# One tile a level behind the other two in a blocked triangular inverse, and one unused half update left out

## The edit

`levels()` now gives steps: in step s tiles 0 and 1 do level s and tile 2 does level s - 1, so tile 2 works in steps 2 to 4. Tile 2's first transpose on TensorE, and the copy of it on ScalarE, move from before level 1 into step 2. In tile 2's level 3, its last, the half update of `d_` is left out with the half-width products that fed it, as was done for level 6 of the other tiles; a counter of updates done (`DONE_AT`) replaces the rule of two per level. The column sums for the layer norm move from between the products of level 1 to the end of step 1, with a wait until tile 2's Gram products have been read. On GpSimd the three causal maskings of `at_`, which came before all level masks, now follow steps 1, 2 and 3.

The diff:

```diff
--- before.py
+++ after.py
@@ -354,14 +354,19 @@
         TILES = range(NT)
 
         def levels():
-            for l in range(1, LEVELS):
-                yield l, [n for n in TILES if n < 2 or l < S_LEVELS]
-
-        LT_AT, k_ = {}, 0
-        for l_, ns_ in levels():
-            for n_ in ns_:
+            for step in range(1, LEVELS):
+                yield step, [(n, step) for n in (0, 1)] + [(2, l) for l in (step - 1,) if 0 < l < S_LEVELS]
+
+        def last_level(n):
+            return LEVELS - 1 if n < 2 else S_LEVELS - 1
+
+        LT_AT, DONE_AT, N_DONE, k_ = {}, {}, 0, 0
+        for step_, items_ in levels():
+            for n_, l_ in items_:
                 k_ += 1
                 LT_AT[l_, n_] = k_
+                N_DONE += 2 if l_ < last_level(n_) else 1
+                DONE_AT[l_, n_] = N_DONE
         N_STEPS = k_
         OUT_BANK = ((0, 4), (5, 6), (0, 4))
         LOGIT_BANK = (5, 6, 0)
@@ -522,20 +527,22 @@
             pool.dma_start(u_state_out, ust[:]).then_inc(s_stq, 16)
 
             pool.wait_ge(s_cst, 32)
-            for n in TILES:
+
+            def causal(n):
                 pool.wait_ge(s_a1d, n + 1)
                 pool.tensor_tensor(tile4(at_, n), tile4(at_, n), mat4("incl_p" if n < 2 else "incl_s"), ALU.mult)\
                     .then_inc(s_causal, 1)
 
-            for l, ns in levels():
-                for n in ns:
+            for step, items in levels():
+                for n, l in items:
                     pool.wait_ge(s_a1d, n + 1)
                     if l == 1:
                         pool.wait_ge(s_e1, n + 1)
                     else:
                         pool.wait_ge(s_x, LT_AT[l - 1, n])
                     pool.tensor_tensor(tile4(lt_, n), tile4(mt_, n), mat4(f"level{l}"), ALU.mult).then_inc(s_lt, 1)
-
+                if step - 1 in TILES:
+                    causal(step - 1)
 
             pool.wait_ge(s_bias, 48)
             pool.wait_ge(s_lt, N_STEPS)
@@ -701,18 +708,23 @@
                        .then_inc(s_vke, 1)
 
 
-            for n in TILES:
+            def start_taken(n):
                 act.wait_ge(s_tr, n + 1)
                 act.activation(flat(d_, n), bank[2 * n], ACT.Copy).then_inc(s_d1, 1)
-            for l, ns in levels():
-                for n in ns:
+
+            start_taken(0)
+            start_taken(1)
+            for step, items in levels():
+                if step == 2:
+                    start_taken(2)
+                for n, l in items:
                     act.wait_ge(s_x, LT_AT[l, n])
                     act.activation(flat(x_, n), bank[2 * n], ACT.Copy).then_inc(s_xs, 1)
-                if l == 2:
+                if step == 2:
                     for c in range(CC):
                         act.wait_ge(s_xc, c + 1)
                         act.activation(lsq3[:, c], cb3[:, c], ACT.Square).then_inc(s_lsq, 1)
-                n = l - 2
+                n = step - 2
                 if 0 <= n < NT:
                     act.wait_ge(s_vk, n + 1)
                     if n == 0:
@@ -721,7 +733,7 @@
                     copy_heads(tile4(vb_, n), bank[6], beta, n)
                     copy_heads(tile4(kbe_, n), bank[7], bec, n)
                     copy_heads(tile4(kd_, n), bank[7], ed, n)
-                elif l == NT + 2:
+                elif step == NT + 2:
                     act.wait_ge(s_ln2, 1)
                     act.wait_ge(s_stq, 32)
                     act.activation(lroot, bank[6][:, 0:T], ACT.Sqrt, bias=epst[:, 1:2], scale=1.0 / (CC * P))\
@@ -1061,22 +1073,20 @@
                 link(dve.tensor_tensor(tile4(e_, n), tile4(mt_, n), mat4("level0"), ALU.mult))
                 dve.tensor_tensor(tile4(e_, n), mat4("ident"), tile4(e_, n), ALU.subtract).then_inc(s_e1, 1)
 
-            for l, ns in levels():
-                for n in ns:
+            for step, items in levels():
+                for n, l in items:
                     dve.wait_ge(s_pq, LT_AT[l, n])
-                    if l < LEVELS - 1:
+                    if l < last_level(n):
                         dve.tensor_tensor(halves(flat(d_, n), l, 0), halves(flat(d_, n), l, 0), halves(bank[2 * n], l, 0),
                                           ALU.subtract).then_inc(s_de, 1)
-                    else:
-                        dve.nop().then_inc(s_de, 1)
                     dve.tensor_tensor(halves(flat(e_, n), l, 1), halves(flat(e_, n), l, 1), halves(bank[2 * n + 1], l, 1),
                                       ALU.subtract).then_inc(s_de, 1)
-                if l == 1:
+                if step == 1:
                     dve.wait_ge(s_ln, 1)
                     for c in range(CC):
                         dve.scalar_tensor_tensor(cb3[:, c], bank[6][:, 0:T], -1.0 / (CC * P), cb3[:, c], ALU.mult, ALU.add)\
                            .then_inc(s_xc, 1)
-                if l == NT + 2:
+                if step == NT + 2:
                     dve.wait_ge(s_lroot, 1)
                     dve.wait_ge(s_lsq, CC)
                     link(dve.reciprocal(lroot, lroot))
@@ -1084,7 +1094,7 @@
                         dve.tensor_tensor(cb3[:, c], cb3[:, c], lroot, ALU.mult).then_inc(s_lnd, 1)
 
             for n in (1, 2):
-                dve.wait_ge(s_de, 2 * N_STEPS)
+                dve.wait_ge(s_de, N_DONE)
                 dve.tensor_tensor(tile4(d_, n), qkv3[:, 0:H, n * P:(n + 1) * P], tile4(eg_, n), ALU.mult).then_inc(s_qg, 1)
 
 
@@ -1573,48 +1583,54 @@
                     mm = pe.transpose(bank[7][:, hs], qkv3[:, H + h, tk], mat("ident"))
                 mm.then_inc(s_vk, 1)
 
-            for n in TILES:
+            def turn_start(n):
                 pe.wait_ge(s_e1, max(n + 1, 2))
                 for h in range(H):
                     mm = pe.transpose(bank[2 * n][:, h * P:(h + 1) * P], tile4(e_, n)[:, h], mat("ident"))
                 mm.then_inc(s_tr, 1)
-            for l, ns in levels():
-                for n in ns:
+
+            turn_start(0)
+            turn_start(1)
+            for step, items in levels():
+                if step == 2:
+                    turn_start(2)
+                for n, l in items:
                     if l == 1:
                         pe.wait_ge(s_d1, n + 1)
                     else:
-                        pe.wait_ge(s_de, 2 * LT_AT[l - 1, n])
+                        pe.wait_ge(s_de, DONE_AT[l - 1, n])
                     pe.wait_ge(s_lt, LT_AT[l, n])
                     for h in range(H):
                         mm = pe.matmul(bank[2 * n][:, h * P:(h + 1) * P], tile4(lt_, n)[:, h], tile4(d_, n)[:, h],
                                        start=True, stop=True)
                     mm.then_inc(s_x, 1)
-                if l == 1:
-                    pe.wait_ge(s_dwc, CC)
-                    for c in range(CC):
-                        mm = pe.matmul(bank[6][:, 0:T], mat("ones"), cb3[:, c], start=(c == 0), stop=(c == CC - 1))
-                    mm.then_inc(s_ln, 1)
-                elif l <= NT + 1:
-                    if l == 2:
+                if 2 <= step <= NT + 1:
+                    if step == 2:
                         pe.wait_ge(s_silu, QC)
                         pe.wait_ge(s_xc, CC)
-                    turn_vk(l - 2)
-                elif l == NT + 2:
+                    turn_vk(step - 2)
+                elif step == NT + 2:
                     pe.wait_ge(s_vke, 3 * H * NT)
                     for c in range(CC):
                         mm = pe.matmul(bank[6][:, 0:T], mat("ones"), lsq3[:, c], start=(c == 0), stop=(c == CC - 1))
                     mm.then_inc(s_ln2, 1)
-                for n in ns:
+                for n, l in items:
                     pe.wait_ge(s_xs, LT_AT[l, n])
                     for h in range(H):
                         hs = slice(h * P, (h + 1) * P)
-                        if l < LEVELS - 1:
+                        if l < last_level(n):
                             pe.matmul(halves(bank[2 * n][:, hs], l, 0), tile4(e_, n)[:, h], halves(tile4(x_, n)[:, h], l, 0),
                                       start=True, stop=True)
                         mm = pe.matmul(halves(bank[2 * n + 1][:, hs], l, 1), tile4(x_, n)[:, h],
                                        halves(tile4(e_, n)[:, h], l, 1), start=True, stop=True)
                     mm.then_inc(s_pq, 1)
-            pe.wait_ge(s_de, 2 * N_STEPS)
+                if step == 1:
+                    pe.wait_ge(s_dwc, CC)
+                    pe.wait_ge(s_a1d, NT)
+                    for c in range(CC):
+                        mm = pe.matmul(bank[6][:, 0:T], mat("ones"), cb3[:, c], start=(c == 0), stop=(c == CC - 1))
+                    mm.then_inc(s_ln, 1)
+            pe.wait_ge(s_de, N_DONE)
             pe.wait_ge(s_vke, 3 * H * NT)
             pe.wait_ge(s_state, 16)
 
```

## The computation

```python
def gated_delta_chunked(q, k, v, g, beta, s0, chunk):
    ...
    m = jnp.einsum('nbhik,nbhjk->nbhij', kb, kc) * jnp.where(pos[:, None] > pos[None, :], decay, 0.0)
    lhs = jnp.eye(chunk, dtype=f32) + m
    rhs = jnp.concatenate([vc * bc[..., None], kb * jnp.exp(gc)[..., None]], axis=-1)
    sol = lax.linalg.triangular_solve(lhs, rhs, left_side=True, lower=True, unit_diagonal=True)
    ...
```

## Where the time went without the edit

| what | value |
|---|---|
| median of 3 runs | 1290.81 us (1290.6 to 1294.8) |
| the profiled execution's own time | 1290.51 us |
| its span | 1288.7 us |
| mean granted TensorE clock | 0.977 |
| TensorE busy | 1185.1 us (92%) |
| VectorE busy | 450.8 us (35%) |
| ScalarE busy | 242.4 us (19%) |
| GpSimd busy | 78.6 us (6%) |
| the stream of `in_w_gate_up` in the chain that ended last | 22% of the span |

### One profiled run, no edit

The page is one execution under the profiler, slowest core; times in us unless marked ns, Lnnn a source line. Parts: engine busy times, 40 slices in busy tenths (PEclk is TensorE's granted clock), DMA queues, the critical chain, the costliest instruction groups (busy, mean ns, idle before and its releaser), DMA issues. The chain is left out here.

```text
span 1288.7 us, 16473 instructions
## 1 busy us (share of the span) xinstructions
PE 1185.1 (92%) x6540; PEld 565.6 (44%) x6556; DVE 450.8 (35%) x887; ACT 242.4 (19%) x426; POOL 78.6 (6%) x81
## 2 busy tenths in 40 slices
PE   6999979998999999999999989899999999998986
PEld 3666669856543433333333324434343343333332
DVE  2989633224553222332213222321322322131224
ACT  2144425323201101010111101011110101011112
POOL 1100144154000000000000000000000000000000
PEclk9999989798899999999999999999999999999998
DMA  9421210016999999999999999889999999999994
GB/s 378 159 87 66 88 25 2 9 48 261 374 374 427 427 431 427 427 431 427 428 431 427 427 430 427 374 333 426 428 429 429 428 429 428 428 429 427 427 428 183
DMA packets 34793, 433.74 MB, mean 337 GB/s; under 512 B 4705, under 2 KB 5089, under 8 KB 8929
## 3 DMA queue, kind: packets, MB, share of 16 engines
q1 hardware_dynamic: 32336, 428.64, 79.2%
q0 software_dynamic: 800, 3.08, 0.7%
q10 hardware_dynamic: 1616, 1.45, 0.3%
HBM read 428.50 MB, written 4.65 MB: 336 GB/s over the span
## 5 line engine op out<-in xcount | busy, mean ns | idle before, releaser
L1851 PE MATMUL bank<-ring,win 128*64 128x512 f32 x1984 | 442.3, 595 | 49.2 <-DMA ring<-in_w_gate_up 48.2
L1851 PEld LDWEIGHTS bank<-ring,win 128*64 128x64 f32 x1984 | 138.4, 137 | 335.4 <-issue 230.9
L1874 PE MATMUL bank<-ring,win 128*64 128x512 f32 x992 | 222.2, 601 | 0.3 <-issue 0.3
L1317 DVE TENSOR_SCALAR win<-bank 128x512 f32<-128x512 f32 x33 | 22.8, 691 | 403.5 <-PE bank L1851 381.6
L1874 PEld LDWEIGHTS bank<-ring,win 128*64 128x64 f32 x992 | 70.2, 138 | 134.0 <-issue 130.0
L816 ACT ACTIVATE win<-win 128x512 f32<-128x512 f32 x33 | 20.8, 630 | 448.7 <-DVE win L1317 448.7
L824 ACT ACTIVATE win<-bank 64x512 f32<-64x512 f32 x64 | 37.8, 591 | 279.0 <-PE bank L1874 264.9
L1251 DVE TENSOR_TENSOR win<-win,qkvc 128x1024 f32<-128x1024 f32 x16 | 19.6, 1226 | 143.0 <-ACT qkvc L842 143.0
L1311 DVE TENSOR_TENSOR xt<-xt,bank 128x512 f32<-128x512 f32 x108 | 67.9, 681 | 2.1 <-PE bank L1824 2.1
L1830 PE MATMUL bank<-qkvc,win 128*128 128x512 bf16 x272 | 64.1, 379 | 4.4 <-issue 2.5
L951 DVE SCALAR_TENSOR_TENSOR cb<-ring,par,cb 128x384 f32<-128x384 f32 x120 | 66.7, 614 | 0.8
(11 more groups left out here) (305 smaller groups left out, 1086.3 us busy)
## 6 DMA issues: line engine op xcount, KB each, us to landing
ring<-in_w_gate_up SPq DMA_DIRECT2D x127, 2048.0 KB, 24.4
ring<-in_w_down SPq DMA_DIRECT2D x63, 2048.0 KB, 21.9
win<-in_w_in SPq DMA_DIRECT2D x3, 2048.0 KB, 7.2
ring<-in_w_in SPq DMA_DIRECT2D x2, 2048.0 KB, 13.6
win<-in_w_out SPq DMA_DIRECT2D x2, 2048.0 KB, 8.5
win<-in_w_in SPq DMA_DIRECT2D x4, 512.0 KB, 10.2
ring<-in_w_gate_up SPq DMA_DIRECT2D x2, 1024.0 KB, 10.0
out_ss<-ring POOLq DMA_DIRECT2D x1, 2048.0 KB, 9.3
```

Source lines behind the costliest of these rows:

```text
L1317: dve.tensor_scalar(g_s, bank[low], LIMIT, None, ALU.min).then_inc(g, 1)
L1851: mm = pe.matmul(bank[half][a * BLK:(a + 1) * BLK], xs[:, k], ring[:, c:c + 512], start=False, stop=(k == KD - 1), skip_group_check=True)
L1874: mm = pe.matmul(bank[7][a * BLK:(a + 1) * BLK], actT[:, q * P + j * BLK:][:, 0:BLK], ring[:, c:c + 512], start=(k == 0), stop=(k == KD - ...
```

## Measured

The kernel now needs 0.78% less time.

| what | before | changed |
|---|---|---|
| median | 1292.26 us (4 runs) | 1281.45 us (4 runs, 1279.58 to 1282.98) |
| ratio to the kernel before | | 0.9922, 95% interval 0.9905 to 0.9938 |
| profiled execution: own time, span | 1290.51, 1288.7 us | 1280.59, 1278.8 us |
| mean granted TensorE clock | 0.977 | 0.981 |
| first load of expert weights | 284.84 us | 275.29 us |

The kernel became faster by 0.62 to 0.95%, 8 to 12 us. In the two profiled executions the weight stream takes as long as before; it only starts earlier. These two lie 9.9 us apart and the medians 10.8 us, for the kernel before varies more (1290.6 to 1294.8 us) and its profiled execution is among its fastest.

A forecast was written before the change was run, and what follows sets the result against it. TensorE was taken as the limit around the change, except at the start of the inverse. After 6.0 us less the transpose, 4.9 + 0.9 + 0.8 = 6.6 us, nearly all reaching the end, gave 1284.4 us, within 1281.5 to 1288.0 us.

The forecast's parts named there:

- fuller steps: Rival in two follow-ups: gain comes from the sample tile running a step behind; at most 2 us lost, ratio near 0.994.
- first level product earlier: Start of the inverse: level 1 can begin near 170.4 us instead of 176.41 us, 6.0 us earlier.
- sample tile's transpose, now in step 2: Start of the inverse: its 1.11 us isn't removed but moves into step 2, leaving 4.9 us.
- unused half update left out: In the inverse: the dropped half update is eight instructions, at 83 instructions per 9.00 us, or 0.9 us.
- TensorE's clock within the inverse: Level 1: 24 instructions took 4.26 us against 2.6 us; of these 1.6 us some 0.8 us expected back.
- a small loss: In the stage between the inverse and the first expert load, a little of the gain may be lost; no size given.
- the gain would reach the end: After the inverse: everything to the first expert load hangs on it, the weight stream paces the rest; nearly all arrives.
- The forecast's way to a slower end: Two-tile first step leaves gaps, lower clock for some 20 us of products: 12 us lost against 5.8 won, 1297 us; slower 0.04.

## Looking back

### Why the forecast was right in direction and mechanism, and too small

The forecast was 1284.4 us from the 1290.81 us of the first three runs, 6.4 us less. Measured were 1281.45 us against 1292.26 us (with a fourth run of the kernel before), a ratio of 0.9922 (0.9905 to 0.9938) or 8 to 12 us less; the median lies 0.05 us below the forecast's range of 1281.5 to 1288.0 us.

The main cause is that TensorE no longer waits for the sample tile at the start of the inverse: in the kernel before, the first product of level 1 came 9.03 us after the last Gram product (the products from which the matrices to be inverted are made), in the changed kernel 3.00 us after it. Two orders had to change together. With only GpSimd's causal maskings put back ahead of the level masks, TensorE waited 8.16 us for a mask and the ratio to the kernel before was 0.9986 (0.9968 to 1.0004). With only the sample tile's transpose put back ahead of step 1 in TensorE's list, it waited 6.00 us for VectorE and the ratio was 0.9968 (0.9955 to 0.9981). In both the sample tile still ran one step behind, without its half update; so it is the earlier start, not fuller steps, that made most of the gain. The column sums moved to the end of step 1 show no wait in the trace: TensorE is busy 8.55 of 8.55 us there.

Point by point, from the end of the Gram products to the first expert load, which took 117.46 us before (167.38 to 284.84) and 107.74 us after (167.55 to 275.29), 9.72 us less. These are two profiled executions, which took 1290.51 and 1280.59 us; the medians lie about 1 us further apart, as the kernel before varies more.

| term | forecast | traces |
|---|---|---|
| first level product earlier | 6.0 us | 6.03 us (9.03 - 3.00) |
| sample tile's transpose, now in step 2 | -1.1 us | -0.44 us (178.65 to 179.09) |
| unused half update left out | 0.9 us | 0.89 us (8.91 - 8.02) |
| TensorE's clock within the inverse | 0.8 us | 1.52 us |
| from the wait behind the inverse to the output projection, same work | none | 1.55 us (23.96 - 22.41) |
| rest (levels 5 and 6) | | 0.17 us |

- The start was sized right. It was read from ScalarE's copy of the prompt tiles' transposes, the first thing that level 1 could hang on once the sample tile was out of the way.
- The transpose was priced from its row in the kernel before, 1.11 us, where TensorE had just waited 6.95 us and ran at half clock (0.50). At full clock (1.00) and between other products it costs 0.44 us.
- The half update was priced right. Left out alone in the old order, it shortened its level from 8.91 to 8.02 us. That kernel's ratio was 0.9981 (0.9968 to 0.9993), about 2 us; the surplus over 0.9 us lay in a stretch behind the inverse with the same work at a higher clock (16.22 us), where the kernel before took 17.76 us in one trace and 19.08 us in another. Whether leaving out the half update has any part in that stays open.
- The clock within the inverse is the term that was mis-sized most: 0.8 us forecast, 1.52 us found. That value is what is left of the gain of 8.00 us up to level 5 (from 45.33 to 37.33 us behind the Gram products) after the other three terms: 8.00 - 6.03 + 0.44 - 0.89. Most of it shows directly: the 24 products of level 1 took 4.26 us in the kernel before, and 24 of the same shape take 2.84 us at clock 1.00 in the changed kernel, 1.42 us less. The forecast expected only half of their surplus back. That the wait causes the fall was shown by filling the wait of the kernel before with 6.17 us of unused products: the clock stayed at 1.00 through the inverse. That kernel gained only 0.7 us in level 1, since at full clock it then waited for GpSimd's masks; the changed kernel has these masks early and so can use the clock.
- Behind the inverse, the forecast allowed for a small loss and left out a gain. After an equal wait of about 2.2 us, the same 41 instructions take 4.57 us at clock 1.00 in both traces of the changed kernel, and 6.20 and 6.19 us at 0.72 in both of the kernel before. But this is not a gain by itself. In the stretch that follows, up to the output projection, the changed kernel takes 17.84 us, where three other kernels that fell right behind the wait took only 16.22 us. Together the two stretches took 22.41 and 22.42 us in the changed kernel and 23.96 and 25.27 us in the kernel before; yet also 22.42 us each in the kernel before with its wait filled, in the kernel before without the half update, and in the changed kernel with the sample tile's transpose put back. Two of these three keep the old order. So the 1.55 us are not shown to come from the change, and why the clock falls where it does there stays open.
- That the gain would reach the end was right: from the first expert load to the end of the span it is 1003.86 us before and 1003.51 us after. A second trace of each gave 1006.03 and 1003.25 us, so the kernel before varies there too.
- The forecast's way to a slower end, half clock over a long stretch, did not occur in the inverse of the changed kernel, whose first four steps run without gaps. It did with GpSimd's maskings put back, after the wait of 8.16 us: in a slower than usual execution of that kernel (1293.98 us, median 1289.2 us) step 1 took 14.70 us at a clock of 0.56, against 8.55 us.

### What to carry to other kernels

When several independent tiles go through the same chain on engines that each keep their list's order, the latest tile holds up all the others wherever its first instruction stands ahead of theirs; let it join a step later, and look for the same block in every engine's list, since one left over takes back most of the gain. Price moved work from a row at the clock that it will have, not from the row behind a wait. A wait of TensorE costs its length and can then cost the lower clock behind it, here some 1.5 us on top of 6.03 us. Before a difference in a later stretch is counted as gain, look at that stretch in several traces of both kernels.

### What the runs showed of the hardware

- TensorE's granted clock fell to 0.50 also where the profile shows no wait: in the changed kernel it stood at 0.50 from about 227.5 to 237.8 us. It fell within the 64 products of 128x32, and before that TensorE had been busy without a gap since 218.95 us. A part of that stretch:

```profile
228.00:237.00 9.00, 9.00 (x44) 9.00 (x44) 0.75 (x1) 1.08 (x2) 0.00 (x0) 0.50 0.00 0
```

- The stretch from those products to the output projection took 16.22 us at a mean clock of 0.79 (the half update left out alone), 17.76 us at 0.71 and 19.08 us at 0.64 (the kernel before twice) and 17.84 and 17.85 us at 0.71 (the changed kernel twice), with the same work. The Trainium skill, "TensorE: Matmul & The Clock Gate", section "What's actually happening", calls the number of products that a kernel runs at the lower clock at its start run-variable; this stretch lies far behind the start, and there the kernel before varies by 1.32 us between two traces and the changed kernel by 0.01 us.
- One long stretch at the lower clock and two shorter ones came to the same time. From the wait behind the inverse to the output projection the changed kernel took 4.57 us at 1.00 and then 17.84 us at 0.71, 22.41 us; with the sample tile's transpose put back it took 6.20 us at 0.72 and then 16.22 us at 0.79, 22.42 us.
